# Last three expert tiles gathered as interleaved half tiles, and six extra matmuls ahead of them

**Profiler page.** How to read it: one execution, slowest core, us unless ns; L and a number is a source line. 1 busy time by engine, 2 the same in 40 slices (tenths; PEclk the granted TensorE clock), 3 DMA queues, 4 the chain that set the end, 5 groups by cost and what they waited for, 6 DMA issues and landing times.

```text
span 390.5 us, 3090 instructions; the slowest of 8 cores (385.7 to 390.5 us)
## 1 busy us (share of the span) xinstructions
PE 241.7 (62%) x957; PEld 94.2 (24%) x957; DVE 224.5 (57%) x467; ACT 105.7 (27%) x292; POOL 90.2 (23%) x93
## 2 busy tenths in 40 slices
PE   0639789998858503787428556565562656666564
PEld 0638766343212100354002001010000111000001
DVE  3679739982912095262498777984349733434333
ACT  2241221242002010042306222072220732222224
POOL 4038020000000000005414633236221273223100
PEclk9999699699999865699655865657555585555556
DMA  7999999999999999998999999999999999999991
GB/s 245 336 300 343 294 366 332 338 346 345 356 331 344 345 342 346 324 318 264 309 341 342 343 339 348 336 352 339 305 341 342 341 345 345 350 337 336 293 344 43
DMA packets 17846, 126.77 MB, mean 325 GB/s; under 512 B 2003, under 2 KB 2275, under 8 KB 2979
## 3 DMA queue, kind: packets, MB, share of 16 engines
q0 software_dynamic: 9360, 67.11, 50.5%
q1 hardware_dynamic: 8290, 59.30, 45.1%
q10 hardware_dynamic: 180, 0.16, 0.1%
HBM read 126.31 MB, written 0.26 MB: 324 GB/s over the span
## 4 chain that ended last, share of the span: by engine, by line
DMA 43%; PE 25%; DVE 17%; issue 6%; ACT 5%; POOL 2%; SPq 1%; DVEq 0%; POOLq 0%
DMA raw<-in_expert_uv,eidx 31%; PE bank L849 22%; DMA ring<-in_wstream 12%; DVE mod L585 6%; DVE raw L826 3%; PE bank L899 2%; POOL raw L398 2%; ACT wd L550 1%; SPq L334 1%; ACT wg L546 1%; ACT L542 1%; ACT L528 1%; DVE cand L794 1%; DVE cand L797 1%; ACT junk L488 1%
## 5 line engine op out<-in xcount | busy, mean ns | idle before, releaser
L849 PE MATMUL bank<-raw,wd 128*64 128x512 f32 x256 | 111.5, 991 | 85.8 <-ACT wd L550 85.8
L826 DVE SCALAR_TENSOR_TENSOR raw<-raw,xn2d 128x1024 f32<-128x1024 f32 x64 | 77.7, 1224 | 84.2 <-DMA raw<-in_expert_uv,eidx 84.1
L398 POOL DMA_INDIRECT raw<-in_expert_uv,eidx x63 | 69.8, 1108 | 235.7 <-DVE eidx L801 124.2
L585 DVE SCALAR_TENSOR_TENSOR mod<-ring,csm,mod 128x512 f32<-128x512 f32 x96 | 75.7, 789 | 6.3 <-DMA mod<-in_b_ada 3.2
L849 PEld LDWEIGHTS bank<-raw,wd 128*64 128x64 f32 x256 | 20.0, 196 | 175.7 <-ACT wd L550 165.9
L542 ACT ACTIVATE gel<-actv 128x1 f32<-128x1 f32 x64 | 12.9, 201 | 130.7 <-DVE raw L826 130.7
L849 PE MATMUL bank<-ring,xw 128*64 128x512 f32 (+1 forms) x80 | 21.8, 596 | 1.7 <-DMA ring<-in_wstream 1.7
L550 ACT ACTIVATE wd<-keep,wg 128x64 f32<-128x64 f32 x64 | 22.2, 348 | 2.1
L546 ACT ACTIVATE wg<-gate,gel 128x1 f32<-128x1 f32 x64 | 18.8, 294 | 2.1
L849 PE MATMUL bank<-ring,xn2T 128*64 128x256 f32 x128 | 15.6, 398 | 0.0
L899 PE MATMUL bank<-latw,xa 128*128 128x160 f32 x64 | 14.3, 396 | 1.4 <-ACT xa L439 1.4
(11 more groups left out here) (188 smaller groups left out, 249.2 us busy)
## 6 DMA issues: line engine op xcount, KB each, us to landing
ring<-in_wstream SPq DMA_DIRECT2D x50, 1024.0 KB, 17.5
latw<-in_lat_w SPq DMA_DIRECT2D x2, 832.0 KB, 26.4
tab<-in_tab SPq DMA_DIRECT2D x1, 1571.5 KB, 38.7
xa<-in_xa SPq DMA_DIRECT2D x1, 1536.0 KB, 20.9
key_sb<-in_keys SPq DMA_DIRECT2D x1, 1024.0 KB, 23.3
raw<-in_expert_uv,eidx POOLq DMA_INDIRECT x63, 19.8
xa<-in_xa SPq DMA_DIRECT2D x1, 512.0 KB, 7.8
wkT<-in_k_upT SPq DMA_DIRECT2D x1, 256.0 KB, 37.9
```

The costliest lines, as they stand in the source:

```text
L398: nc.gpsimd.indirect_dma_start(raw[:, n % NB].rearrange("p a d -> p (a d)"), None, expert_uv, index).then_inc(s_got[n % NB], 16)
L585: last = v.scalar_tensor_tensor(m, ring[:, ring_slot("A", i), k, :], csm[:, 2, 4 * kh + k:4 * kh + k + 1], m, ALU.mult, ALU.add)
L826: v.scalar_tensor_tensor(raw[:, n % NB, 0, :], raw[:, n % NB, 0, :], 1.0, xn2d[:].rearrange("p e n -> p (e n)"), ALU.mult, ALU.mult, accum ...
L849: return nc.tensor.matmul(o, l, r, start=bool(first), stop=bool(last))
```

**Starting point.**

| what | value |
|---|---|
| median of the runs | 394.26 us (392.62 to 394.74) |
| the profiled execution's own time | 392.27 us |
| its span, first to last instruction, slowest core | 390.5 us |
| spans of the 8 cores | 385.7 to 390.5 us |
| PE, DVE, ACT, POOL busy | 62%, 57%, 27%, 23% of the span |
| DMA | 9 tenths or more in all 40 slices but the first and the last |
| HBM read | 126.31 MB, 324 GB/s over the span |

**Task.**

```python
sc, ci = lax.top_k(cand, PEER_TOPK)                 # 16 experts for each of 8 heads
act = jnp.einsum('cd,chkd->chk', xc, expert_u[ec])  # dot with the expert's row u
w = gc * jax.nn.gelu(act)
y = jnp.einsum('chk,chkd->cd', w, expert_v[ec])     # weighted sum of the rows v
h = h + gate2 * rmsnorm(y2, g_post2[l])
```

**Change tried.** The last three tiles, 61 to 63, are gathered as half tiles, in the order u61, u62, v61, u63, v62, v63. `last_idx` gets three columns for u and three for v, and each half has a semaphore of its own. DVE waits for the half u of a tile, PE for the half v. After each of the tiles 55 to 60, PE does one more matmul, `ones` (128x128) by half of `xn2d` (128x512), into bank 2, which nobody reads.

```diff
+TAIL = 3
+FULL = SLOTS - TAIL
+TAIL_ORDER = ((0, 0), (1, 0), (0, 1), (2, 0), (1, 1), (2, 1))
+BUSY = 6
...
-            for n in range(SLOTS):
+            for n in range(FULL):
...
-                pool.wait_ge(s_eidx, RPAIRS + 1)
-                for i, loaded in enumerate((s_got[n % NB], s_last_v)):
...
+            pool.wait_ge(s_eidx, RPAIRS + 1)
+            half_rows = expert_uv.rearrange("e (i d) -> (e i) d", i=2)
+            for t, i in TAIL_ORDER:
+                n = FULL + t
+                if i == 0:
+                    pool.wait_ge(s_y, n - NB + 1)
+                index = bass.IndirectOffsetOnAxis(ap=last_idx[:, i, t:t + 1], axis=0)
+                nc.gpsimd.indirect_dma_start(raw[:, n % NB, i, :], None, half_rows, index).then_inc(s_last[t][i], 16)
...
-                dve.wait_ge(s_got[n % NB], 16 * (n // NB + 1))
+                dve.wait_ge(*((s_got[n % NB], 16 * (n // NB + 1)) if n < FULL else (s_last[n - FULL][0], 16)))
...
-                pe.wait_ge(*((s_last_v, 16) if n == SLOTS - 1 else (s_got[n % NB], 16 * (n // NB + 1))))
+                pe.wait_ge(*((s_got[n % NB], 16 * (n // NB + 1)) if n < FULL else (s_last[n - FULL][1], 16)))
...
                 expert(n)
+                if FULL - BUSY <= n < FULL:
+
+                    matmul(bank[2][:], ones[:], xn2d[:, 0, :], True, True)
```

More of the change, by code:

```diff
@@ L188, in build @@
         eidx = at("eidx", 75, [P, RPAIRS, TOPK], U32)
-        last_idx = at("last_idx", 75.5, [P, 2], U32)
+        last_idx = at("last_idx", 75.5, [P, 2, TAIL], U32)
         junk = at("junk", 76, [P, HALF])
@@ L300, in build @@
         s_gate = sem("gates_ready")
-        s_last_v = sem("last_v_gathered")
+        s_last = [[sem(f"last_{w}_gathered{t}") for w in "uv"] for t in range(TAIL)]
         s_got = [sem(f"expert_gathered{i}") for i in range(NB)]
@@ L395, in _ @@
                     pool.wait_ge(s_y, n - NB + 1)
[L396 to L400, removed]
-                pool.wait_ge(s_eidx, RPAIRS + 1)
-                for i, loaded in enumerate((s_got[n % NB], s_last_v)):
-                    index = bass.IndirectOffsetOnAxis(ap=last_idx[:, i:i + 1], axis=0)
-                    nc.gpsimd.indirect_dma_start(raw[:, n % NB, i, :], None,
-                                                 expert_uv.rearrange("e (i d) -> (e i) d", i=2), index).then_inc(loaded, 16)
+                index = bass.IndirectOffsetOnAxis(ap=eidx[:, p, k:k + 1], axis=0)
+                nc.gpsimd.indirect_dma_start(raw[:, n % NB].rearrange("p a d -> p (a d)"), None, expert_uv, index
+                                             ).then_inc(s_got[n % NB], 16)
+            pool.wait_ge(s_eidx, RPAIRS + 1)
[6 more added lines that the diff above has]
+                nc.gpsimd.indirect_dma_start(raw[:, n % NB, i, :], None, half_rows, index).then_inc(s_last[t][i], 16)
         @block.scalar
@@ L805, in route @@
                     dve.wait_ge(s_eidx, RPAIRS)
-                    last_pick = eidx[:, p, TOPK - 1:TOPK]
-                    v.tensor_scalar(last_idx[:, 0:1], last_pick, 2.0, None, ALU.mult)
-                    v.tensor_scalar(last_idx[:, 1:2], last_pick, 2.0, 1.0, ALU.mult, ALU.add).then_inc(s_eidx, 1)
+                    last_picks = eidx[:, p, TOPK - TAIL:TOPK]
+                    v.tensor_scalar(last_idx[:, 0, :], last_picks, 2.0, None, ALU.mult)
+                    v.tensor_scalar(last_idx[:, 1, :], last_picks, 2.0, 1.0, ALU.mult, ALU.add).then_inc(s_eidx, 1)
             def gates(p):
```

**Estimate beforehand.** The prediction took the tail to be bound by PE behind dot, gelu, gate and weights. Gain 1.2 to 1.7, taken as 1.45, with packets at 0: 394.26 - 1.45 = 392.8 us, range 391.2 to 394.9.

**Outcome.** Run time stayed within half a per cent, down by 0.37%.

| | before | after |
|---|---|---|
| median of 20 runs each, on one chip | 394.27 us | 392.51 us |
| the profiled execution, its span | 392.27, 390.5 | 390.79, 389.0 |
| sum of squares after L, slowest core | 5.92 us | 3.71 us |
| the same, mean of 8 cores | 5.90 us | 3.86 us |

The ratio is 0.9963 with an interval of 0.9947 to 0.998: by it the kernel became 1.46 us faster (394.27 x 0.0037; 0.8 to 2.1 by the interval). L stands throughout for the moment at which the second of the last three megabytes has landed. Before, that is when the dot product of tile 62 starts. With the new order it is when the dot product of tile 63 starts, because its half u is now the end of the second megabyte.

A forecast was written before the change was run, and what follows sets the result against it.

The forecast's parts named there:

- The tail is bound by PE behind the weights, not by the last bytes: End of kernel: data in by about L + 1.5, PE starts its last 3.66 us of work only later.
- the lower clock: Tiles 62 and 63 on PE at 1.2 GHz: squares at L + 4.69 in place of L + 5.92, gain 1.2 us.
- x: Time from L until v62 has landed: taken as 1.0 us, between 0.4 and 1.66.
- PE starts tile 63 about 2.2 later: Last tile on PE: starts when its weights are ready, L + 2.23, with all data in by about L + 1.5.
- The floor of ACT: Table load and root behind the last weights: squares no sooner than L + 3.72, capping every variant's gain at 2.2 us.
- The clock rises at about 365: Extras from 358.77 keep PE without pause, raising its clock from 1.2 to 2.4 GHz about 5 us later.
- The clock is lost again on some core, which then sets the time: After the extras stop: 1.2 GHz for tile 63, on some cores tile 62 too; gain 1.2 to 1.7 us.
- The first rival: Clock stays high to the end on all slow cores: gain 2.2, 392.1 us; chance 0.25.
- my own test: Sign in the profile after: forecast wrong if squares start 3.7 us after u63's landing; expected 4.2 to 4.8.
- The added packets cost 0: 18 packets more for each DMA engine from two more gathers: taken as 0, upper bound 6.1 us.
- The rival on the slower side: Gather queue, 373 to 382: halves cost more than their bytes; 0.08 us a packet uses up 1.45; chance 0.08.
- The gathers wait for nothing new: POOL's two gathers more and the extras delay no gather; free as long as landing takes 20 us.

The follow-up runs named there:

- the change again: Kernel of the change with no edit, run once in the second set and once in the third: 392.86 us, ratio 0.997, and 392.11 us, ratio 0.9977.
- the order alone: The change without the six extra matmuls: 398.16 us, ratio 0.9996 to the kernel before.
- the four extras: The change with extras after tiles 58 to 61 alone, in place of six: 390.99 us, ratio 0.9948 to the kernel before.
- the third profile: Profile of the unedited change in the third set, where one core held the clock throughout: 392.11 us, ratio 0.9977 to the kernel before.
- the extras by themselves: The kernel before, with its own gather order and one split tile, plus one extra matmul after tiles 55 to 60: 398.42 us, ratio 0.9994.

**Why the number was right, and which steps missed.**

The gain came out as forecast (1.45 us, measured 1.46), and some luck is in that: the change again gave 1.2 and 0.9, not all steps held, and misses cancel in two places.

- **The tail is bound by PE behind the weights, not by the last bytes: right for the kernel before.** There PE starts tile 63 1.1 to 1.6 after v63 has landed. With the order alone the squares stand 4.70 after L, where the prediction has 4.69 for the lower clock, but that is luck: the four cores that stayed at 1.2 GHz have 5.06 to 5.64, since x was larger, and four others had the clock back in time. (The gain of 1.9 given for x = 0.4 should be 1.8.)
- **"PE starts tile 63 about 2.2 later", all data in by L + 1.5: wrong.** With the clock up PE starts tile 62 at L + 1.3 to L + 1.4, so x was 1.35 where I had taken 1.0, inside the bounds. Tile 63 follows 1.23 to 1.26 after it on the seven cores that held the clock, at L + 2.6, and not at L + 2.23. It starts there because v63 lands at L + 2.41 to L + 2.54. The kernel before shows the same: v63 lands at L + 2.46 on core 0 and at 2.42 to 2.85 on the others, so my reading of the windows was wrong. They add up what 16 engines move, and the gather is complete with the last increment of its semaphore; those of v63 come from 379.95 to 383.01 on core 0 after the change, and 41 GB/s still flow there between 382 and 383.
- **The floor of ACT, L + 3.72 and a gain of 2.2: right in size, wrong in mechanism.** 3.71 on core 0, 3.66 to 3.80 on the seven cores that held the clock. But ACT alone is ready at L + 3.60, for the squares start there when v63 is early; they need not wait for the end of the root's row. What sets 3.71 is the landing of v63 at 2.46, 0.14 to the start of tile 63, its 1.08 and 0.04 to the squares. That this sum falls on my floor is luck.
- **The clock rises at about 365: right,** on all cores, between 358 and 365.4. The first extra took 1.83 and those at the higher clock 1.12 by themselves, where I had 0.93 from four in a row. That cost nothing, PE having some 1.2 us free for each tile. On core 2 the clock fell between two extras and rose again, as I had it for such a case.
- **The clock is lost again on some core, which then sets the time: right in the mechanism, not in every execution.** One core of eight lost it in the first profile, five in the second, seven in the third. In the second and third the slowest core was one of them; in the first it was core 0, which had held it. The first rival, a clock held on all slow cores, would have been taken for true by the first profile alone, where my own test ("the squares start 3.7 after it") had me wrong on core 0. The extra after tile 61 shows its price: with it the clock is up for the last three tiles on 24 cores of 24 (the four extras among them), and it is worth 0.57 (0.20) and 0.29 (0.21) us in the mean of spans. By the squares it is 0.6 to 0.7. The rule of the Trainium skill, "TensorE: Matmul & The Clock Gate", section "Why this matters for your kernels", that short pauses do not cost the clock, is not borne out by core 0 of the third profile, which lost it behind pauses of 0.83 and 1.84 us.
- **The added packets cost 0: wrong, but small.** 0.11 us for each split tile, so 0.25 in all. The rival on the slower side had the right mechanism at 0.012 us a packet, where it needed 0.08 to use up the gain. The Trainium skill, "DMA: Bandwidth & Descriptors", section "Anatomy of one DMA — SWDGE (gpsimd) path", gives each such transfer a fixed 2.0 us. My estimate from it, 2.0 for each transfer more, does not hold in this queue: twelve transfers more took 1.4 us together.
- **How the sum stands.** The squares moved towards L by 5.90 - 4.25 = 1.65 (mean of the three profiles); less 0.25 for the packets that is 1.4, and 1.46 was measured. I had 1.45 as the middle between 1.2 and 1.7, with nothing for the packets. The term for the squares was sized a little low, the one for the packets at nothing, and the two cancel. The three measures of the change (1.46, 1.2 and 0.9) scatter more than these terms differ, so the time itself does not confirm them one by one.
- **The gathers wait for nothing new: right.** They were issued at 357.59 to 365.63 on core 0, and no landing was late for it.
- **L moved by 1.1 us in the profiled execution,** past my own bound of 1. Most of it (0.83) was there before the first half was read, so it is the scatter between two executions. From tile 60 to the last dot product L is 0.3 later here and 0.4 to 0.6 later in the two repeats, of which the packets explain 0.25.

What stays open: the extras by themselves left the mean of spans 0.35 (0.17) lower although the squares did not move, so differences of 0.4 us between kernels are not explained by anything here. Neither do these runs show that both parts are needed in the strict sense: their two ratios of 0.9996 and 0.9994 have intervals of 0.2% on each side, wide enough to hold half of the change's gain.

**What to carry to other kernels.**

When the end of a stream is a chain of small works, reorder the last pieces so that the input of the longest chain lands before the input that is needed only at its end, and count both what other engine becomes the floor (here a table load on ACT, ready at L + 3.60) and when the last transfer is complete (here L + 2.46, some 1 us after the byte rate has dropped). Matmuls that warm the clock must reach up to the last work they serve: stopping them two tiles early lost the clock on 13 of 24 cores. And look at several executions of all cores before a mechanism is called right, since one profile here showed the rival's picture.

**What the runs showed of the hardware.**

- With extras of one row PE worked without a pause for 29 us on core 0, and the granted clock stayed at 1.2 GHz (between two extras stands a tile of 128 rows); with extras of 128 rows it rose in every profile of every kernel that had them.
- A one-row matmul of 512 columns took no less than one of 128 rows: 2.07 us against 1.83 to 2.08 at 1.2 GHz.
- Splitting a 1 MB gather in two cost 0.11 us in a full queue (one profile, twelve tiles).
- A gather is complete later than the bytes suggest: v63 of the kernel before landed at L + 2.46 on core 0, where windows of 0.2 us show 20 GB/s from L + 2.0 and nothing from L + 2.2. The last three halves land 1.19 to 1.32 apart on the eight cores after the change.
- Once up, the clock fell on core 3 after the change behind a pause of 0.95 us and within one of 1.39, and held on core 2 through one of 2.13, so the longest pause alone does not tell whether it falls.
